# First stage of an eight-core streaming encoder: input read token-major and transposed on TensorE, or read already transposed

### What is the reference?

```python
h = rmsnorm(x, norm_gain)            # x * rsqrt(mean(x*x) + EPS) * gain, D_MODEL = 1024
z = h @ w_in                         # q 1024, k 256, v 256, attention gate 1024, pool input 1024,
                                     # pool gate 1024, two merge gates of 1024
q = rmsnorm(q per head of 64, q_gain); k = rmsnorm(k per head of 64, k_gain)
attn_o = windowed attention (16 heads, 4 key/value heads, bias, sinks)
pool_o = (trailing means of pool input - pool input) @ pool_w * pool_scale
a = (attn_o * silu(ag)) @ w_attn_br;  p = (pool_o * silu(pg)) @ w_pool_br
y = x + (sigmoid(ma) * a + sigmoid(mp) * p) @ w_out
```

### What does the change do?

The core reads x only in its transposed form xT, by chunks of 416 tokens. ScalarE squares it, VectorE adds the eight blocks of squares to one (for chunk 0 there is no such addition, and TensorE sums all eight), a float32 matmul with a matrix of 1/1024 gives the mean on all partitions, ScalarE takes the root (Ln, Exp), and VectorE writes hT directly. The transposes and the token-major copy of x are gone. All ten units of a chunk are done together, and a pair of units shares one mean step, in banks 5 and 6, and one Ln and one Exp of twice the width. The k and v weights have buffers of their own outside the ring. The first pool gate waits for x and the last unit's root and scaling; the waits for the state outputs move to the attention gates.

```diff
+SQUARES = ((1, 0, 0, 1), (1, 1, 0, 2), (2, 0, 1, 1), (2, 1, 1, 2), (3, 0, 1, 7), (3, 1, 1, 8), (4, 0, 2, 4), (4, 1, 2, 5))
+SUMS = {(0, 3): 1, (0, 4): 2, (1, 3): 1, (1, 4): 2, (1, 9): 1, (2, 0): 2, (2, 6): 1, (2, 7): 2}
+MEANS = ((0, 5), (1, 5), (2, 1), (3, 0))
+NORMS = {(c, n): range(2 * (n - 6), 2 * (n - 5)) for c in range(2) for n in range(6, 10)}
+NORMS.update({(c, n): range(n - 4 + c, n - 3 + c) for c in range(2, 4) for n in range(4 - c, 12 - c)})
+STATIC = (("k", 0, 0), ("k", 1, 0), ("v", 0, 0), ("v", 1, 0))
...
@@ -70,57 +78,45 @@
     waiting = []
-    nt = [0]
     def unit(typ, i, c):
         step("qa", typ, i, c, banks=[bk.rot(0, 5)], blocks=[(typ, i, 0)])
-        flush()
         waiting.append((typ, i, c))
-    def flush():
-        while waiting:
-            step("qb", *waiting.pop(), banks=[bk.use(5)])
-    def turn():
-        nt[0] += 1
-        return bk.use(6 + nt[0] % 2)
-    def xb(t):
-        step("xb", t, banks=[turn()])
-    def values(t):
-        for sq in range(1 if t < NT else 2):
-            step("v", t, sq, banks=[turn()], blocks=[("v", 0, 0), ("v", 1, 0)])
-    step("gain", banks=[bk.use(0), bk.use(1)])
-    step("xa", 0)
-    for t in NEW_TILES[0]:
-        if t < 3:
-            step("xa", t + 1)
-        xb(t)
-        if t < 3:
-            values(t)
+    def mean(c):
+        step("ms", c, banks=[bk.rot(0, 5)])
+    def norms(c, ks):
+        for k in ks:
+            step("ht", c, k)
+    for p in range(4):
+        step("sq", 0, p)
+    mean(0)
+    norms(0, range(8))
     for c in range(NCH):
-        nxt = NEW_TILES[c + 1] if c + 1 < NCH else []
-        old = NEW_TILES[c][3:] if c == 0 else NEW_TILES[c]
-        for n, (typ, i) in enumerate([("k", 0), ("k", 1), ("q", 0), ("q", 1), ("q", 2), ("q", 3)]):
+        vs = [(t, sq) for t in TILES[c] for sq in range(1 if t < NT else 2)]
+        for n, (typ, i) in enumerate([("k", 0), ("k", 1)] + [("q", i) for i in range(8)]):
             unit(typ, i, c)
-            for t in nxt[n:n + 1]:
-                step("xa", t)
-            for t in old[n:n + 1]:
-                values(t)
-            if n >= 2:
-                for t in nxt[n - 2:n - 1]:
-                    xb(t)
-        if c == 0:
-            step("setup", banks=[bk.use(5)])
+            for cs, p, cw, nw in SQUARES:
+                if (cw, nw) == (c, n):
+                    step("sq", cs, p)
+            if 0 <= n - 4 < len(vs):
+                step("v", *vs[n - 4], banks=[bk.use(7)], blocks=[("v", 0, 0), ("v", 1, 0)])
+            if (c, n) in MEANS:
+                mean(c + 1)
+            if (c, n) in NORMS:
+                norms(c + 1, NORMS[c, n])
+            if (c, n) in SUMS:
+                step("tree", c + 1 if (c, n) not in ((1, 9), (2, 6), (2, 7)) else c + 2, SUMS[c, n])
+            if len(waiting) == 3:
+                step("qb", waiting.pop(0), waiting.pop(0))
+        if c == 2:
+            step("setup", banks=[bk.use(7)])
     step("toeplitz")
-    for i in range(4, 8):
-        for c in range(NCH):
-            unit("q", i, c)
-    flush()
+    step("qb", waiting.pop(0), waiting.pop(0))
...
-        xbuf = gpf[:, 0:XS * 1024].rearrange("p (i c) -> p i c", i=XS)
-        sqr = gaf[:, 3584:4416].bitcast(BF16).rearrange("p (i c) -> p i c", i=4)
-        rst = gaf[:, 4416:4416 + 4 * CH].rearrange("p (i c) -> p i c", i=4)
+        xbuf = [gpf[:, 8 * CH * i:8 * CH * (i + 1)].rearrange("p (k c) -> p k c", k=8) for i in range(2)]
+        xbuf.append(arena[:, AT:AT + 8 * CH].rearrange("p (k c) -> p k c", k=8))
+        fixed = arena[:, AT + 8 * CH:AT + 8 * CH + 2048].bitcast(BF16).rearrange("p (i c) -> p i c", i=4)
+        rst = gpf[:, 16 * CH:20 * CH].rearrange("p (i w c) -> p i w c", i=2, w=2)
+        sqf = gaf[:, 0:3328].rearrange("p (k c) -> p k c", k=8)
+        sqr = gaf[:, 3328:4160].bitcast(BF16).rearrange("p (i c) -> p i c", i=4)
+        rsx = gaf[:, 4160:4992].rearrange("p (i c) -> p i c", i=2)
...
+        pb56 = psum[:, 5 * 512:7 * 512].rearrange("p (f c) -> p f c", f=2)
...
-        def x_load(e, t):
-            n = 128 if t < NT else 32
-            e.dma_start(out=xbuf[0:n, t % XS, :], in_=x[t * 128:t * 128 + n, :]).then_inc(x_in[t % XS], 16)
+        def x_load(e, c):
+            for p in range(2):
+                e.dma_start(out=xbuf[c % 3][:, 4 * p:4 * p + 4, :].rearrange("p k c -> p (k c)"), in_=xT[2 * c + p]).then_inc(x_in[2 * (c % 3) + p], 16)
...
-            for t in range(4):
-                x_load(e, t)
+            for p in range(4):
+                e.dma_start(out=xbuf[0][:, 2 * p:2 * p + 2, :].rearrange("p k c -> p (k c)"), in_=xT[p // 2, :, (p % 2) * 2 * CH:(p % 2 + 1) * 2 * CH]).then_inc(x0_in[p], 16)
             e.dma_start(out=pars[:, :], in_=par).then_inc(par_in, 16)
-            for t in range(4, XS):
-                x_load(e, t)
+            x_load(e, 1)
+            e.wait_ge(w_in[4], 16)
+            x_load(e, 2)
             e.dma_start(out=tb, in_=rb).then_inc(rb_in, 16)
             e.dma_start(out=G_sb, in_=cG).then_inc(rb_in, 16)
             e.dma_start(out=invc[:, :, :], in_=cINV.rearrange("p (a b) -> p a b", a=8)).then_inc(inv_in, 16)
             for kind, a, banks, blocks in steps:
-                if kind == "xa":
-                    t, = a
-                    if t + XS < NX:
-                        e.wait_ge(hp_done, t + 1)
-                        x_load(e, t + XS)
+                if kind == "ht":
+                    c, k = a
+                    if k == 7 and c + 3 < NCH:
+                        e.wait_ge(h_done, 8 * (c + 1))
+                        x_load(e, c + 3)
...
+            def load_fixed(i):
+                typ, j, _ = STATIC[i]
+                e.dma_start(out=fixed[:, i, :], in_=wts[STORED.index((typ, j))]).then_inc(fixed_in[i], 16)
+            load_fixed(0)
+            e.wait_ge(x0_in[2], 16)
+            load_fixed(1)
+            for i in range(3):
                 load(i)
-            e.wait_ge(x_in[3], 16)
-            for i in range(4, RING):
+            load_fixed(2)
+            load_fixed(3)
+            for i in range(3, RING):
                 load(i)
...
...
-                        e.wait_ge(*full(("qb",) + units[n_q - 5]))
+                        e.wait_ge(mean_full, (n_q - 5) // 2 + 1)
                     e.activation(out=sqr[:, n_q % 4, :], in_=pb[b][:, 0:CH], func=AF.Square).then_inc(sq_done, 1)
                 elif kind == "qb":
-                    b, u = banks[0]
-                    i = units.index(a) + 1
-                    e.wait_ge(filled[b], u)
-                    if i > 4:
-                        e.wait_ge(*gone(("qa",) + units[i - 5]))
-                    e.activation(out=rst[:, i % 4, :], in_=pb[b][:, 0:CH], func=AF.Ln, bias=EPS).then_inc(emptied[b], 1)
-                    e.wait_ge(emptied[b], u)
-                    e.activation(out=rst[:, i % 4, :], in_=rst[:, i % 4, :], func=AF.Exp, scale=-0.5).then_inc(rs_done, 1)
+                    n = units.index(a[0]) // 2 + 1
+                    e.wait_ge(mean_full, n)
+                    if n > 2:
+                        e.wait_ge(*gone(("qa",) + units[2 * n - 6]))
+                        e.wait_ge(*gone(("qa",) + units[2 * n - 5]))
+                    e.activation(out=rst[:, n % 2, :, :], in_=pb56[:, :, 0:CH], func=AF.Ln, bias=EPS).then_inc(mean_gone, 1)
+                    e.wait_ge(mean_gone, n)
+                    e.activation(out=rst[:, n % 2, :, :], in_=rst[:, n % 2, :, :], func=AF.Exp, scale=-0.5).then_inc(rs_done, 1)
...
-                    if i == 0 and c == 0:
-                        e.wait_ge(hp_done, NX)
+                    if i == 0 and c == 0 and typ == "pg":
+                        e.wait_ge(h_done, 8 * NCH)
                         e.wait_ge(*gone(("qa",) + units[-1]))
+                    elif i == 0 and c == 0:
...
-                if kind == "xa":
-                    t, = a
-                    n = 128 if t < NT else 32
-                    e.wait_ge(stat, 3 * (t + 1))
-                    if t == 0:
-                        for i in range(2):
-                            e.wait_ge(*gone(("gain",), i))
-                    if t >= 4:
-                        e.wait_ge(*full(("xb", t - 4)))
-                    e.scalar_tensor_tensor(out=hp[0:n, t % 4, :], in0=xbuf[0:n, t % XS, :], scalar=st[0:n, t, 2:3], in1=gain_bc[0:n, :], op0=ALU.mult, op1=ALU.mult).then_inc(hp_done, 1)
-                elif kind == "xb":
-                    t, = a
-                    n = 128 if t < NT else 32
-                    b, u = banks[0]
-                    e.wait_ge(filled[b], u)
-                    e.tensor_copy(out=hT[:, :, tile_cols(t)], in_=pb[b][:, :].bitcast(BF16).rearrange("p (k c) -> p k c", k=8)[:, :, 0:n]).then_inc(emptied[b], 1)
+                if kind == "ht":
+                    c, k = a
+                    if c == 0 and k == 0:
+                        e.wait_ge(par_in, 16)
+                    e.wait_ge(rx_done, c + 1)
```

(176 more changed lines are left out.)

56 lines of the change are left out of this document (24 added, 32 removed).

### What does the profiler show before the change?

The page is one execution under the profiler, slowest core; times in us unless marked ns, Lnnn a source line. Parts: engine busy times, 40 slices in busy tenths (PEclk is TensorE's granted clock), DMA queues, the critical chain, the costliest instruction groups (busy, mean ns, idle before and its releaser), DMA issues.

```text
span 729.7 us, 12247 instructions; the slowest of 8 cores (721.7 to 729.7 us)
## 1 busy us (share of the span) xinstructions
PE 658.8 (90%) x3868; PEld 347.9 (48%) x3868; DVE 295.5 (40%) x466; ACT 337.2 (46%) x596; POOL 171.5 (24%) x233
## 2 busy tenths in 40 slices
PE   3777877999999999995677999999999999999998
PEld 2444443555555555551232444444455555555554
DVE  1465553330002445454688454555552222112243
ACT  4276664883333323346776777776721111111100
POOL 3100001000006867340000122222223223223210
PEclk9999999999999999998998999999999999999999
DMA  8968758112220123130002444353367876653463
GB/s 190 243 174 116 96 150 126 30 30 36 38 44 11 22 42 44 29 49 11 1 15 37 90 73 60 58 74 59 59 132 187 184 167 143 131 106 59 71 177 149
DMA packets 36270, 64.08 MB, mean 88 GB/s; under 512 B 3665, under 2 KB 18193, under 8 KB 36210
## 3 DMA queue, kind: packets, MB, share of 16 engines
q0 software_dynamic: 17552, 31.27, 28.2%
q1 hardware_dynamic: 18656, 32.05, 16.2%
q10 hardware_dynamic: 2, 0.00, 0.0%
HBM read 82.39 MB, written 12.64 MB: 130 GB/s over the span
## 4 chain that ended last, share of the span: by engine, by line
PE 67%; ACT 11%; issue 8%; DMA 4%; POOL 4%; DVE 4%; ACTq 0%; DVEq 0%; POOLq 0%
PE psum L972 57%; DMA ring<-wts 4%; ACT ga L706 2%; PE psum L1051 2%; PE psum L1077 2%; PE psum L1081 2%; ACT arena L736 2%; ACT ga L681 2%; PE psum L1028 2%; ACT ga L708 1%; PE psum L1067 1%; POOL arena L641 1%; POOL arena L645 1%; POOL arena L649 1%; ACT arena L767 1%
## 5 line engine op out<-in xcount | busy, mean ns | idle before, releaser
L972 PE MATMUL psum<-hT,ring 128*128 128x416 bf16 x2000 | 377.9, 343 | 11.0 <-DVE hT L817 5.5
L972 PEld LDWEIGHTS psum<-hT,ring 128*128 128x128 bf16 x2000 | 193.5, 99 | 173.4 <-issue 29.1
L592 POOL DMA_DIRECT2D ring<-wts x116 | 63.4, 549 | 304.9 <-PE psum L972 291.1
L795 ACT ACTIVATE arena<-psum 128x416 bf16<-128x416 f32 x48 | 24.7, 517 | 122.1 <-PE psum L972 122.0
L736 ACT ACTIVATE arena<-psum 128x1024 bf16<-128x1024 f32 (+1 forms) x70 | 65.2, 932 | 17.9 <-PE psum L1051 15.1
L940 DVE SCALAR_TENSOR_TENSOR arena<-arena,psum 128x416 f32<-128x416 bf16 x48 | 28.2, 588 | 109.1 <-PE psum L972 109.1
L870 DVE TENSOR_TENSOR arena<-arena 128x1024 bf16<-128x1024 bf16 (+1 forms) x70 | 45.0, 648 | 51.4 <-ACT arena L736 36.4
L972 PE MATMUL psum<-ga,ring 128*128 128x416 bf16 x320 | 62.9, 339 | 0.8 <-DMA ring<-wts 0.8
L972 PE MATMUL psum<-gp,ring 128*128 128x416 bf16 x320 | 62.9, 339 | 0.0
L972 PE MATMUL psum<-qm,ring 128*128 128x416 bf16 x320 | 58.4, 339 | 0.0
L898 DVE TENSOR_TENSOR arena<-arena 128x860 f32<-128x860 f32 (+1 forms) x20 | 21.4, 1072 | 74.0 <-ACT arena L760 67.4
(11 more groups left out here) (84 smaller groups left out, 632.5 us busy)
## 6 DMA issues: line engine op xcount, KB each, us to landing
ring<-wts POOLq DMA_DIRECT2D x116, 256.0 KB, 4.4
gp<-x SPq DMA_DIRECT2D x16, 512.0 KB, 14.8
yT<-arena SPq DMA_DIRECT2D x28, 208.0 KB, 2.0
arena<-xT SPq DMA_DIRECT2D x6, 832.0 KB, 5.8
scr<-ga SPq DMA_DIRECT2D x1, 3072.0 KB, 34.1
arena<-scr SPq DMA_DIRECT2D x4, 512.0 KB, 7.8
pw_sb<-xT SPq DMA_DIRECT2D x6, 208.0 KB, 4.4
xrx<-xT SPq DMA_DIRECT2D x6, 208.0 KB, 5.0
```

The lines of the kernel that those rows point to most:

```text
L592: e.dma_start(out=ring[:, i % RING, :], in_=wts[STORED.index((typ, j))]).then_inc(w_in[i % RING], 16)
L795: e.activation(out=th[:, n_m % 2, w, :], in_=pb[b][:, 0:CH], func=AF.Tanh, scale=0.5).then_inc(emptied[b], 1)
L972: ins = e.matmul(pb[b][:, 0:CH], lhsT=wb[:, kc, :], rhs=src[:, kc, cols(c)], start=(kc == 0), stop=(kc == 7))
```

### How long did it take before?

| what | value |
|---|---|
| time, median of 3 runs | 733.7 us (732.4 to 736.34) |
| time of the profiled execution | 731.2 us |
| its span on the slowest core (core 4) | 729.7 us |
| spans of the 8 cores | 721.7 to 729.7 us |
| PE busy | 658.8 us (90%) |
| ACT busy | 337.2 us (46%) |
| DVE busy | 295.5 us (40%) |
| POOL busy | 171.5 us (24%) |
| mean granted TensorE clock, by core | 0.981 to 0.991 |

### Did it help?

The edit hardly moved the run time (+0.3%).

Over 20 runs each, the kernel before took 733.66 us in the median and the changed one 735.5 us. The ratio of the two is 1.003 (95% interval 1.0019 to 1.0041): 2 us slower, where 21 us faster had been forecast.

A forecast was written before the change was run, and what follows sets the result against it. TensorE and ScalarE, nearly balanced, were taken to bound the stage before the first pool gate: head to about 22 us, 4 us for weights, 112 us of chunks, ending near 139 us; 23 us sooner less 2 gave 713 us, range 704 to 723.

The forecast's parts named there:

- the stage ahead of the first pool gate: Stretch up to the first pool gate's start at 162.0 us: forecast to end near 139 us, 23 us sooner, reaching the end nearly whole.
- TensorE and ScalarE are thus nearly balanced, and I take 22.5 us per chunk: Stage before the first pool gate: 20.6 us TensorE and 19.5 us ScalarE work per chunk, taken as 22.5, 112 us in all.
- 20.6 us per chunk for TensorE: TensorE before the first pool gate: units 71, v groups 19, head means 9, float32 means 4, together 103 us.
- ScalarE's 19.5 us: ScalarE per chunk: ten squares of 0.5 us, five Ln and Exp pairs, 3.4 us squares of x, 1 us root.
- float32 means of chunks 1 to 4: TensorE's float32 sums of squares of x: some 4 us, from about 0.9 us per instruction, two to each sum.
- The way to the other side: Wide Ln, Exp and squares of x exhaust five banks: chunk 29 us, stage end 171, kernel 743 us; slower by over 0.5%: 0.03.
- The head: Start of the stage: x chunk 0 at about 12 us, TensorE in full work from about 22 us, some 4 us lost to weights.

### Why was the prediction wrong?

It said: the stage ahead of the first pool gate (normalisation of x, the 50 units of k and q, v) ends 23 us sooner, since transposes and small steps go, and the end of the kernel follows it nearly whole. The measured ratio is 1.003 (1.0019 to 1.0041), 735.5 us against a forecast of 713.

**Main cause.** The change groups head means, Ln and Exp of two units and so lengthens the path after which a unit's PSUM bank comes back (3.3 us from the means of a pair to the next use of the first bank), with five banks in rotation of which the mean of x takes one at times. With that grouping alone undone the kernel took 723.64 us, 13 us less than the changed one and 1.5% less than the one before. So the pairing cost more than all the rest of the change saved. The second cause is the additions of the squares of x on VectorE, in order among the scalings: with the sums moved to TensorE as bfloat16 matmuls it took 727.18 us. With both it took 716.3 us, 2.6% less than before, which is nearly what had been forecast for the change.

Two things stay open. The largest row of TensorE's waits is that for hT, the normalised and transposed input, of the next chunk of 416 tokens: 10.1 us in the changed kernel, 8.6 us without the additions, 8.1 us with the pairing undone and still 5.2 us with both. And the squares of x on ScalarE were in every run, so their share was not measured; in one place of the trace the means of a pair were done at 73.3 us, a square of x of 1.58 us stood ahead on ScalarE, and the pair's Ln began at 75.0 us.

**The step that failed.** It was "TensorE and ScalarE are thus nearly balanced, and I take 22.5 us per chunk". This adds up the work of the fuller engines and puts 2 us on it. Measured: 28.4 us per chunk, with TensorE at work for 20.3 of 26.9 us in the one chunk at full clock. The work had been priced well: the sum gave 20.6 us per chunk for TensorE, and ScalarE's 19.5 us was rather too much (13.8 to 19.3 measured). VectorE had no term in it, neither its 3.7 us of additions per chunk nor its place in the way of a bank. What no sum of work can give is a loop across engines: a unit (eight matmuls) fills a bank, ScalarE squares, TensorE takes means, ScalarE does Ln and Exp in 0.87 and 0.90 us, VectorE scales in 0.65 us, and only then is the bank free. In that loop the pair counts twice: each step on ScalarE is nearly twice as wide, and it cannot begin before the second unit is through. TensorE waited for a scaling six times. Four of the waits, 1.55 to 1.77 us each, came after the mean of x had taken one of the five banks; with the additions left out they were there as before, 1.55 to 2.19 us each. The sixth, 3.5 us, is at the first pool gate, which the plan gives the bank of the last unit. With four banks in rotation the last unit happens to have another bank than the gate, and the gate waited 1.3 us. Some 2 us of the stage are thus an accident of numbering, by an estimate from these two waits; no run changed that alone.

The forecast's sums have two slips besides. Its float32 means of chunks 1 to 4 are "some 4 us" at 0.9 us per instruction and two instructions each, which would be 7.2 us; this did no harm, since such a mean costs 0.7 us at full clock, 2.8 us for the four (6.1 us busy as measured, part of it at the low clock). And it set 139 us, an end on TensorE, against 162.0 us, a start on ScalarE; TensorE itself began the first gate at 158.3 us before, so 3.7 us of the 23 were not there to be won.

**The way to the other side had most of the mechanism.** The prediction named it: wide Ln and Exp and the squares of x hold up the square that the next head mean needs, "five banks run out, and a chunk takes 29 us". It gave slower by over 0.5% a chance of 0.03, and within 0.5%, where the result lies, 0.04. The chunk time came out nearly as in that sentence, 28.4 us. The place did not: TensorE waited 2.8 us for such squares, and 8.4 us for banks behind the wide Ln, the wide Exp and the scaling themselves; and of the 5.9 us more per chunk a part is the additions and the clock, which the sentence does not have. Its end, 743 us, did not come, since the head was shorter. The rows to see the loop with were there. Two units take 2.8 us, and a wide Ln, a wide Exp and a scaling, at about 1, 1 and 0.65 us with the gaps between them, take as long; the scaling is this row of the kernel before, 0 to 185 us:

```profile
L838 DVE SCALAR_TENSOR_TENSOR qm<-psum,pars,ga 128x416 bf16<-128x416 f32 x40 | 26.0, 650 | 46.6 <-ACT ga L708 46.6
```

**The head.** Forecast: full work from about 22 us, and 4 us lost to weights. Measured: the first unit began at 17.9 us, and TensorE's waits hold none for weights. That gave 8 us back, against the 29 us that the five chunks took more; 8 and 29 make up the 21 us between the forecast end of the stage, 139 us, and 159.7 us.

**The clock.** The forecast took the low clock into account in the head only. Chunks 0 and 2 had mean granted clocks of 0.83 and 0.89, and their matmuls were busy 25.1 and 23.8 us against 20.3 us in chunk 1 at 1.00; about 0.8 us of chunk 2 is the bias set-up. So waits cost twice: some 7 us of the stage went in those two chunks beside the waits, an estimate from these busy times. The low stretches follow pauses, as this table of short stretches of the changed kernel shows (columns: stretch, length, PE busy and count, granted clock, DMA share, GB/s):

```profile
36.40:40.00 3.60, 3.60 (x10) 0.55 1.04 269
...
80.30:83.00 2.70, 2.11 (x8) 0.56 0.00 0
84.00:87.00 3.00, 3.00 (x9) 0.50 0.00 0
159.80:163.50 3.70, 3.70 (x14) 0.63 0.98 232
```

In order of the rows, TensorE had stood 1.73 us for the additions, 3.09 us for hT, another 0.73 us for additions, and 3.52 us for the last pair's scaling. At 0.50 TensorE was at the lower of its two levels, 1.2 GHz: nine matmuls in 3.0 us, where at full clock eight take 1.41 us. The Trainium skill, "TensorE: Matmul & The Clock Gate", section "A second HAM failure mode: psum-queue depth-cycling", says that cycling through PSUM banks can leave small pauses so often that the clock goes back and forth between its two levels. The trace agrees only in that the clock fell behind pauses. None of these pauses was a wait in the rotation of five banks, and behind the bank waits of 1.55 us at 71.4 and 90.9 us a unit's eight matmuls took 1.57 us, as at full clock.

The last of the rows slows the first pool gates: 51 matmuls fell in 160 to 170 us, at a mean clock of 0.87, against 59 in the kernel before at 1.00. Eight matmuls are 1.4 us; with the 1.0 us by which the stage ends later this makes 2.4 us, the size of the measured loss. That last sum compares single cores and is an estimate.

**What held.** Behind the stage nothing was won or lost that matters: with the pairing undone the stage ended 12.9 us sooner than in the changed kernel, and the kernel 13 us. And loads did not bound it there: the DMA engines moved next to nothing from about 58 to 100 us.

### What carries over to other kernels?

Where engines hand buffers round, work out the loop beside the sums: the time from the last use of a buffer by its filler until it is free again, against what the filler can still do with the buffers left, counting every other user of the same rotation. Doing two items in one instruction saves fixed cost but lengthens that loop by almost one item's work at each step; where no engine is full, the loop is what counts. Where one rotation of buffers follows another, see which buffer the first user of the new one gets, and whose it was. Before making an engine's work smaller, see whether it was full.

### What did the runs show of the hardware?

Widening saves little on ScalarE: an Ln of 416 columns from PSUM took 0.512 us and one of 832 took 0.860 us, an Exp 0.550 and 0.897 us. So a pair costs 0.16 and 0.20 us less than two singles, 0.84 us per 1,000 columns and about 0.16 us fixed by the Ln rows. The Trainium skill, "ScalarE: Activation LUTs", section "What ACT_TABLE_LOAD costs", gives 186 ns and 0.833 ns per element with immediate scale and bias; by the rows the rate agrees (0.84 and 0.83 ns), and the fixed part is 0.16 us for Ln, a little below the page's, and 0.20 us for Exp, a little above.

The float32 sums of 416 columns took two instructions each, 0.69 us apart from 8.4 to 12 us and 0.35 us apart from 12.5 us on. The granted-clock column reads 1.00 for both stretches, so in the head it does not show the slow start that the distances show. A sum costs 0.7 us, where a bfloat16 matmul of that width costs 0.18 us: eight bfloat16 blocks cost only twice one float32 sum, and save 3.7 us of additions.
